# One loop over pairs of experts on TensorE that starts at expert 0 and not at expert 2

### Which function is being tuned?

```python
def moe(h, w_router, b_router, w_gate_up, b_gate_up, w_down, b_down):
    xf = h.reshape(t, d)
    logits = xf @ w_router + b_router
    top_v, top_i = lax.top_k(logits, TOP_K)          # TOP_K = 4 of 32
    gates = jax.nn.softmax(top_v, axis=-1)
    ...                                              # rows sorted by expert, in blocks
    def expert_block(args):
        xb, eid = args
        gu = xb @ w_gate_up[eid] + b_gate_up[eid]    # 1024 -> 2 * 1024
        gate = jnp.minimum(gu[:, :D_FF], SWIGLU_LIMIT)
        up = jnp.clip(gu[:, D_FF:], -SWIGLU_LIMIT, SWIGLU_LIMIT)
        glu = gate * jax.nn.sigmoid(gate * SWIGLU_ALPHA)
        return ((up + 1.0) * glu) @ w_down[eid] + b_down[eid]   # 1024 -> 1024
    out = lax.map(expert_block, (x_blocks, block_expert))
    y = zeros.at[row_tok].add(out * row_gate[:, None])

x = x + hybrid_mixer(rmsnorm(x), ...)
x = x + moe(rmsnorm(x), ...)
return rmsnorm(x, norm_final_g)
```

### What does the change do?

TensorE's loop begins at expert 0, so experts 0 and 1 are no longer written out. What was special to them becomes semaphores that hold for each pass (the halves of x, the uses of a chunk's quarters and half) or a block under a branch: the scatter of an even expert now exists twice, with a start of the sums and without. The first refills no longer raise their chunk's semaphore part by part: they count on one common semaphore, GpSimd waits for all of them, through the first chunk of expert 3, and then raises each chunk's semaphore once. The turning of the gates of all experts moves from between expert 0's first two chunks into the block for expert 4, with its copy on VectorE, and the start of the sums moves to expert 5.

```diff
-PE_FROM, PE_TO = 2, E - 2
+PE_FROM, PE_TO = 0, E - 2
...
-            slots[expert_slot(it, j)] += IN_PARTS.get(g, 1)
+            slots[expert_slot(it, j)] += IN_PARTS.get(g, 1) if g < RING else 1
...
-                            load(it, j, it, slice(p * CHUNK // parts, (p + 1) * CHUNK // parts))
+                            load(it, j, it, slice(p * CHUNK // parts, (p + 1) * CHUNK // parts), s_refill if g >= RING else None)
...
             pool.wait_ge(s_moved, 2)
-            pool.sem_inc(s_slot[expert_slot(2, 1)], 16)
+            pool.wait_ge(s_refill, 16 * (sum(parts for g, parts in IN_PARTS.items() if g >= RING) - 1))
+            for g in IN_PARTS:
+                if g >= RING:
+                    pool.sem_inc(s_slot[expert_slot(*LOAD_ORDER[g])], 16)
...
+            place_gates(0, slot1[:, :])
+            dve.tensor_copy(gates_t..., gates... .broadcast_to([P, TT, SPLITS, E])).then_inc(s_gtk, 1)
-            place_gates(0, slot1[:, :])
-            dve.wait_ge(s_gt, 1)
-            dve.tensor_copy(gates_t[:, :, :], bank[6][:, 0:T]...).then_inc(s_gtk, 1)
...
                 if isinstance(it, int) and it == COUNT_AT:
+                    dve.wait_ge(s_gt, 1)
+                    dve.tensor_copy(gates_t[:, :, :], bank[3][:, T:2 * T]...).then_inc(s_gtk, 1)
                     place_extras()
...
-                    if isinstance(it, int) and it == 0 and k == 2:
-                        pe.wait_ge(s_xt, 1)
+                    if isinstance(it, InLoop) and k == 2:
+                        pe.wait_ge(s_xt, number(it) * 2 + 2)
...
-            def scatter(it):
-                pe.wait_ge(s_z, number(it) + 1)
-                first = isinstance(it, int) and it == 0
-                if first:
-                    pe.wait_ge(s_gtk, 3)
-                    pe.wait_ge(s_more, 1)
+            def add_scattered(it, first):
                 for t in range(TT):
                     for nn in range(2):
                         r = slice(nn * SLOTS, (nn + 1) * SLOTS)
-                        for c in column_parts(it):
-                            ins = mm(y_ps[t][nn][:, c], p_t_of(it)[r, t * P:(t + 1) * P], z[r, c],
-                                     start=first, stop=False, skip_group_check=True)
-                        ins.then_inc(s_y, 1)
+                        mm(y_ps[t][nn][:, :], p_t_of(it)[r, t * P:(t + 1) * P], z[r, :],
+                           start=first, stop=False, skip_group_check=True).then_inc(s_y, 1)
+
+            def scatter(it):
+                pe.wait_ge(s_z, number(it) + 1)
+                if isinstance(it, InLoop) and it.odd == 0:
+                    with pe.If(it.first == 0):
+                        pe.wait_ge(s_more, 1)
+                        add_scattered(it, True)
+                    with pe.If(it.first > 0):
+                        add_scattered(it, False)
+                else:
+                    add_scattered(it, False)
 
             def products(it, following):
...
-                if known == 0:
-                    pe.wait_ge(s_xt_a, 1)
-                else:
-                    pe.wait_ge(s_xt, number(it) + 1)
+                pe.wait_ge(s_xt, number(it) * 2 + (1 if isinstance(it, InLoop) else 2))
                 gate_up(it, 0, range(4))
-                if known == 0:
-                    turn_gates4()
                 turn_gates(it)
...
                         (count_extras, fill_table)[it.odd]()
-                        if it.odd == 0:
-                            start_sums()
+                        (turn_gates4, start_sums)[it.odd]()
...
-            for it in range(PE_FROM):
-                products(it, it + 1)
             with pe.Fori(PE_FROM, PE_TO, 2) as first:
```

More of the change, by code:

```diff
@@ L211, in build @@
         z = at("z", [P, HALF], 8192 + 2048)
-        gates4 = at("gates4", [P, TT, SPLITS, E], 8192 + 2048)
         act, gu_b = row((("act", [P, F // P, SLOTS], f32), ("gu_b", [P, 2, 4, SLOTS], f32)), 16384, 20480)
@@ L328, in build @@
         s_slot = [sem(f"slot{i}_loaded") for i in range(RING)]
+        s_refill = sem("first_refills_parts_loaded")
         s_used = sem("chunk_used")
@@ L408, in build @@
         s_xT_a = sem("first_x_half_turned")
-        s_xt_a = sem("first_x_t_half_ready")
         s_xr = sem("x_row_ready")
@@ L538, in _, with load @@
                 sp.dma_start(ring[mix_slot(c)][:, :], src).then_inc(s_slot[mix_slot(c)], 16)
-            def load(it, j, e, c=slice(0, CHUNK)):
+            def load(it, j, e, c=slice(0, CHUNK), done=None):
                 at_c = slice(j % 2 * CHUNK + c.start, j % 2 * CHUNK + c.stop)
@@ L545, in load @@
                     src = w_expert[ds(e, 1), j // 2, :, at_c].rearrange("e p n -> p (e n)")
-                sp.dma_start(ring[expert_slot(it, j)][:, c], src).then_inc(s_slot[expert_slot(it, j)], 16)
+                sp.dma_start(ring[expert_slot(it, j)][:, c], src).then_inc(s_slot[expert_slot(it, j)] if done is None else done, 16)
             def load_fours():
@@ L924, in evacuate @@
                 sigmoid(it, 0)
-                if isinstance(it, int) and it == 0:
-                    act_e.wait_ge(s_gt, 1)
                 keep_gate_up(it, 1)
@@ L1014, in link @@
                 dve.wait_ge(s_dve, steps[0])
+            dve.sem_inc(s_gur, 1)
             made = [0]
@@ L1419, in keep_turned @@
                                   bank[3][:, :].rearrange("p (f a s) -> p a f s", f=4, a=2),
-                                  g.broadcast_to([P, 2, 4, SLOTS]), ALU.mult).then_inc(s_xt, 1)
+                                  g.broadcast_to([P, 2, 4, SLOTS]), ALU.mult).then_inc(s_xt, 2)
             for i in range(2):
@@ L1427, in _ @@
                                   cols[:, COL_FFN:COL_FFN + KT].rearrange("p (a f s) -> p a f s", a=2, s=1)[:, :, f, :]
-                                  .broadcast_to([P, 2, 2, SLOTS]), ALU.mult).then_inc((s_xt_a, s_xt)[i], 1)
-            dve.tensor_copy(gates4[:, :, :, :], gates[:, :, :].rearrange("p t (a e) -> p t a e", a=1)
+                                  .broadcast_to([P, 2, 2, SLOTS]), ALU.mult).then_inc(s_xt, 1)
+            place_gates(0, slot1[:, :])
+            dve.tensor_copy(gates_t[:, :, :].rearrange("p t (a e) -> p t a e", a=SPLITS), gates[:, :, :].rearrange("p t (a e) -> p t a e", a=1)
                             .broadcast_to([P, TT, SPLITS, E])).then_inc(s_gtk, 1)
-            place_gates(0, slot1[:, :])
-            dve.wait_ge(s_gt, 1)
-            dve.tensor_copy(gates_t[:, :, :], bank[6][:, 0:T].rearrange("e (t p) -> e t p", t=TT)).then_inc(s_gtk, 1)
             dve.wait_ge(s_cnt, 1)
@@ L1468, in activate_half @@
                                   .broadcast_to([P, 2, 4, SLOTS]), ALU.add).then_inc(s_gur, 1)
-                dve.wait_ge(s_gur, it * 2 + (h + 1))
+                dve.wait_ge(s_gur, it * 2 + (h + 2))
                 dve.tensor_scalar(gu_b[:, 0, :, :], gu_b[:, 0, :, :], LIMIT, None, ALU.min).then_inc(s_gl, 1)
@@ L1494, in activate @@
                 if isinstance(it, int) and it == COUNT_AT:
+                    dve.wait_ge(s_gt, 1)
+                    dve.tensor_copy(gates_t[:, :, :], bank[3][:, T:2 * T].rearrange("e (t p) -> e t p", t=TT)).then_inc(s_gtk, 1)
                     place_extras()
@@ L1926, in turn_gates4 @@
                 for t in range(TT):
-                    ins = nc.tensor.transpose(bank[6][:, t * P:(t + 1) * P],
-                                              gates4[:, t, :, :].rearrange("p a e -> p (a e)"), ident[:, :])
+                    ins = nc.tensor.transpose(bank[3][:, T + t * P:T + (t + 1) * P], gates_t[:, t, :], ident[:, :])
                 ins.then_inc(s_gt, 1)
@@ L1979, in gate_up @@
                                  start=k == 0, stop=k == KT - 1)
-                    if isinstance(it, int) and it == 0 and j < 2:
+                    if isinstance(it, InLoop) and it.odd == 0 and j < 2:
                         if kk < 3:
                             ins.then_inc(s_quarter, 1)
-                    elif isinstance(it, int) and kk == 1 and (it == 0 or (it, j) == (1, 0)):
+                    elif isinstance(it, InLoop) and kk == 1 and (it.odd == 0 or j == 0):
                         ins.then_inc(s_half, 1)
@@ L1986, in gate_up @@
                     ins.then_inc(s_used, 1)
-            def column_parts(it):
-                n = 2 if isinstance(it, int) and it == 1 else 1
-                return [slice(i * HALF // n, (i + 1) * HALF // n) for i in range(n)]
             def down(it, j, ks):
@@ L2003, in down @@
                     for a in range(2):
[L2004 to L2007, removed]
+                        ins = mm(bank[0][a * SLOTS:(a + 1) * SLOTS, :], act_of(it)[:, k, :], w[:, kk, a, :],
+                                 start=k == 0, stop=k == KT - 1)
+                    if isinstance(it, InLoop) and it.odd == 0 and kk == 1:
                         ins.then_inc(s_half, 1)
@@ L2018, in turn @@
                 pe.wait_ge(s_guk, number(it) * 2 + (h + 1))
```

(23 more changed lines are left out.)

### Where does the old version spend its time?

The page is one execution under the profiler, slowest core; times in us unless marked ns, Lnnn a source line. Parts: engine busy times, 40 slices in busy tenths (PEclk is TensorE's granted clock), DMA queues, the critical chain, the costliest instruction groups (busy, mean ns, idle before and its releaser), DMA issues.

```text
span 1015.5 us, 12847 instructions
## 1 busy us (share of the span) xinstructions
PE 995.3 (98%) x5004; PEld 417.3 (41%) x5004; DVE 286.4 (28%) x699; ACT 151.3 (15%) x320; POOL 13.7 (1%) x30
## 2 busy tenths in 40 slices
PE   9999999999999999999999999998999999999997
PEld 8899734333333333333333333332333333333334
DVE  4998522222221222222221122212222222122122
ACT  2421311111111111111111111111111111111112
POOL 2010000000000000000000000000000000000000
PEclk9999999999999999999999999999999999999999
DMA  9986999999999999999999999999999999999996
GB/s 365 424 365 272 384 415 414 426 431 429 427 427 432 434 430 431 430 432 440 439 429 436 429 439 429 436 431 427 429 432 434 427 432 430 432 425 429 429 418 275
DMA packets 23511, 423.88 MB, mean 417 GB/s; under 512 B 2872, under 2 KB 3520, under 8 KB 8000
## 3 DMA queue, kind: packets, MB, share of 16 engines
q1 hardware_dynamic: 22464, 422.09, 97.6%
q10 hardware_dynamic: 1024, 1.47, 0.4%
HBM read 422.51 MB, written 1.05 MB: 417 GB/s over the span
## 4 chain that ended last, share of the span: by engine, by line
PE 87%; DMA 11%; SPq 1%; issue 0%; ACT 0%; POOL 0%; DVE 0%; ACTq 0%; PEldq 0%; DVEq 0%; POOLq 0%
PE bank L1978 38%; PE bank L2005 19%; PE y L2049 5%; DMA ring<-in_w_expert 5%; PE bank L1837 5%; PE bank L1604 4%; DMA ring<-in_w_fours 4%; PE bank L2023 3%; DMA ring<-in_w_down_last 3%; PE y L1778 2%; PE bank L1913 2%; PE bank L1675 1%; PE bank L1611 1%; PE bank L2029 1%; PE bank L2105 1%; PE y L1597 1%
## 5 line engine op out<-in xcount | busy, mean ns | idle before, releaser
L1978 PE MATMUL bank<-ring,x_t 128*64 128x512 f32 x1984 | 447.3, 597 | 0.2 <-DVE x_t L1425 0.2
L1978 PEld LDWEIGHTS bank<-ring,x_t 128*64 128x64 f32 x1984 | 134.2, 137 | 262.4 <-issue 259.7
L2005 PE MATMUL bank<-ring,act 128*64 128x512 f32 (+1 forms) x968 | 223.0, 592 | 6.5 <-DMA ring<-in_w_expert 3.6
L1465 DVE TENSOR_TENSOR gu_b<-bank,bias_t 128x512 f32<-128x512 f32 x64 | 44.2, 691 | 322.7 <-PE bank L2023 322.6
L2005 PEld LDWEIGHTS bank<-ring,act 128*64 128x64 f32 x968 | 67.2, 137 | 131.5 <-issue 131.2
L911 ACT COPY gu_sb<-bank 128x512 f32<-128x512 f32 x64 | 37.5, 586 | 222.7 <-PE bank L1978 222.7
L1418 DVE TENSOR_TENSOR x_t<-bank,cols 128x512 f32<-128x512 f32 x30 | 20.8, 692 | 165.2 <-PE bank L1913 165.2
L2049 PE MATMUL y<-z,p_t 64*128 64x512 f32 (+1 forms) x248 | 59.7, 601 | 0.0
L1837 PE MATMUL bank<-x_sb,p_row 128*64 128x512 f32 x248 | 58.5, 592 | 0.0
L1404 DVE TENSOR_SCALAR p_row<-slot,rank,rstd 128x64 f32<-128x64 f32 x62 | 16.6, 310 | 147.7 <-PE bank L2029 147.7
L915 ACT ACTIVATE act<-gu_b 128x256 f32<-128x256 f32 x62 | 25.8, 417 | 191.0 <-DVE gu_b L1471 191.0
(11 more groups left out here) (304 smaller groups left out, 551.0 us busy)
## 6 DMA issues: line engine op xcount, KB each, us to landing
ring<-in_w_expert SPq DMA_DIRECT2D x48, 4096.0 KB, 25.1
ring<-in_w_expert SPq DMA_DIRECT2D x33, 2048.0 KB, 14.9
ring<-in_w_expert SPq DMA_DIRECT2D x16, 1024.0 KB, 8.1
ring<-in_w_in SPq DMA_DIRECT2D x4, 2048.0 KB, 26.0
ring<-in_w_down_last SPq DMA_DIRECT2D x10, 512.0 KB, 19.6
ring<-in_w_out SPq DMA_DIRECT2D x2, 2048.0 KB, 27.4
ring<-in_w_expert SPq DMA_DIRECT2D x8, 512.0 KB, 4.8
ring<-in_w_down_last SPq DMA_DIRECT2D x3, 1024.0 KB, 35.1
```

Of the source, the lines that this page charges most:

```text
L1465: dve.tensor_tensor(gu_b[:, :, :, :], bank[2][:, :].rearrange("p (f a s) -> p a f s", a=2, f=4), bias_t[:, :, 4 * h:4 * h + 4, ds(e, 1)] . ...
L1978: ins = mm(bank[h][a * SLOTS:(a + 1) * SLOTS, :], x_t_of(it)[:, k, :], w[:, kk, a, :], start=k == 0, stop=k == KT - 1)
L2005: ins = mm(bank[0][a * SLOTS:(a + 1) * SLOTS, c], act_of(it)[:, k, :], w[:, kk, a, c], start=k == 0, stop=k == KT - 1)
```

### How long did it take before?

| what | value |
|---|---|
| median of three runs | 1017.21 us |
| span of the profiled execution | 1015.5 us |
| TensorE (PE) busy | 995.3 us, 98% |
| VectorE busy | 286.4 us, 28% |
| ScalarE busy | 151.3 us, 15% |
| moved by DMA | 423.88 MB, mean 417 GB/s |
| share of the chain that ended last | PE 87%, DMA 11% |
| granted TensorE clock | 9 tenths or more in every slice |

### What happened to the run time?

The edit hardly moved the run time (+0.25%).

The changed kernel took 1019.72 us (median of nine runs, 1018.57 to 1021.20) against 1017.21 us: ratio 1.0025, 95% interval 1.0017 to 1.0034. It is slower by 2.5 us.

What follows compares the result with a forecast made beforehand. Loads of the experts' weights were taken to bound the kernel. Middle losses vanish in 6.6 us of waits, leaving expert 0's net of -0.4 to +0.5 us: 1017.2 us expected, between 1015.9 and 1018.8.

Steps and rivals of the forecast that it cites:

- What TensorE loses in the middle is given back at the waits for loads: Through the long middle: TensorE's gains or losses are given back at three late waits, 6.6 us in all.
- The branch ahead of the scatter: At each even expert's scatter, behind the wait for z: if 0.2 us, fifteen cost 3 us, taken up by 6.6 us of waiting.
- Expert 0's start moves by -0.4 to +0.5 us: At expert 0: gate turning removed, at most 0.44 us; loop entry and register waits added, about 0.15 us allowed.
- The common semaphore makes no new wait: At expert 2: seven chunks, 14.7 MB, land by 166 us, ahead of its start at 178.30 us, so no new wait.
- The strongest way to a slower kernel is that TensorE's instructions arrive late at expert 0, for 1019.7 us: At expert 0, entering the loop or jumping over blocks: 2.5 us never given back, 1019.7 us; any slower outcome had chance 0.15.
- Only two things move the end, the start of the freeing of chunks and a stall that runs the transfers dry: At the kernel's end: only when expert 0 starts freeing chunks (transfers at 346 GB/s there) or a long stall matters; no size.

### Why was the prediction wrong?

The main cause first. The change made TensorE's program some 530 instructions shorter ahead of the last two experts, and so moved them within the 16 KB blocks in which that program is loaded by DMA. One such load then ran beside the last store, on a DMA engine that the store needs too, and SyncE's wait for the stores grew from 2.3 to 3.9 us. Code that never runs shows it. On one chip, the changed kernel took 1019.71 us with 256 instructions of it, a whole block, and 1017.96 us with 20; the kernel before took 1016.94 us there, and 1019.03 us with 236. The two shifts, 1.8 and 2.1 us, are most of the 2.5 us measured.

- **"What TensorE loses in the middle is given back at the waits for loads": right for TensorE, and for the transfers only from about 300 us on.** The branch ahead of the scatter was priced at a guessed 0.2 us for each of fifteen even experts. It showed 0.28 us at fourteen, 3.9 us in all, and TensorE's waits for the streamed weights fell from 6.6 to 2.6 us. Expert 30 began at 954.77 us and before at 954.67. What TensorE lost ahead of 281 us the transfers did not get back, as told below.
- **"Expert 0's start moves by -0.4 to +0.5 us": right.** The wait ahead of its first product grew from 0.15 to 0.24 us, and the time from that product to the second chunk's first fell from 4.17 us (127.75 - 123.58) to 3.95 us (126.96 - 123.01).
- **"The common semaphore makes no new wait": right.** Expert 2 starts without one, and with that part of the change alone the kernel took 1016.94 us against 1017.04.
- **"The strongest way to a slower kernel is that TensorE's instructions arrive late at expert 0, for 1019.7 us": the right size by luck, in the wrong place.** Its 2.5 us came from no row. TensorE waited for no instructions there. The loads of its program cost time at the end, through the DMA engines, with TensorE itself done or waiting for weights.
- **"Only two things move the end, the start of the freeing of chunks and a stall that runs the transfers dry": this is the step that failed.** A third does: what else the DMA engines carry in the last microseconds. The sum counted instructions as time on TensorE alone and had no term for their loading, 0.25 MB of 424. But a transfer is over when the slowest of its 16 engines is, a program load of 16 KB held one engine for 0.97 us, and behind the last store no work is left that could cover that. By the traces the step was also too narrow in placing the shortness of room at expert 0 alone: the transfers still waited for TensorE at 281 us.

The Trainium skill, "Runtime: NRT & Kernel Launch", section "Instruction fetch mechanics", calls the cost of crossing a 16 KiB boundary "one DMA tail-bump, mostly hidden". The trace agrees for the nine loads up to 162.5 us, to which no wait of TensorE is put down; at the end it was 1.6 us behind the last store.

The remainder is what the place of the program leaves. With its last experts at the old place in the block the changed kernel was 1.0 us above the kernel before, ratio 1.0008 with an interval of 0.9999 to 1.0017; with half a block of padding, and with the old turning of the gates executed again, the ratios were 1.0015 and 1.0013, with intervals above 1. In all five traces with the changed program the last store is issued 0.65 to 1.7 us later than the 1012.44 us of the kernel before; in the other two with the old program it is 0.1 and 0.25 us earlier. Part of this is that expert 0 starts at 122.9 to 123.8 us in these executions, with no order between the two programs. No run takes this apart, but the traces show two parts of it.

The first arises at 281 us. There SyncE still waits for TensorE before each load, so the transfers are short of room as at expert 0. The load that is issued at 281.03 us in both traces comes 157.45 us behind the start of expert 0 before (123.58 us) and 158.02 us behind it after (123.01 us). SyncE waits 9.4 us for TensorE ahead of it before, and 10.5 us after. The 0.57 us fit two scatters behind the new branch, at experts 2 and 4, 0.28 us each; the turning of the gates, moved from expert 0 to expert 4, lies ahead of this load in both. The load and the rate of the transfers, before and then after:

```profile
281.03 0.33 SPq L566 DMA_DIRECT2D ring<-in_w_expert  x1
280.00:305.00 25.00, 24.84 (x118) 8.55 (x116) 5.75 (x15) 3.55 (x7) 0.00 (x0) 1.00 1.00 423
...
281.03 0.33 SPq L565 DMA_DIRECT2D ring<-in_w_expert  x1
280.00:305.00 25.00, 24.84 (x118) 8.54 (x116) 5.75 (x15) 3.55 (x7) 0.00 (x0) 1.00 0.99 416
```

The three traces with the old program moved 423 to 427 GB/s there, the five with the changed one 406 to 416. Counted from the start of expert 0 and averaged over the 16 engines, the last piece of the weights lands at 881.4 to 881.5 us in the three and at 881.8 to 882.2 us in the five, 0.3 to 0.8 us later. The slower first refills, 315 to 360 GB/s from 128 to 132 us in the five traces against 392 to 402 in the three, are not this loss: from 150 to 180 us the five moved 424 to 427 GB/s against 415 and 416, some 0.3 MB more, which makes up most of it, and neither the common semaphore nor the missing pause makes them slow, as the two runs showed.

The second part is the spread of the 16 engines over the last weights. From 960 us to the last of them it changed by more than 0.15 us only at the first piece behind a load of the program, in all eight traces: by +1.55 us at 995.8 us in the changed kernel, by +1.4 at 992.6 us in the one 20 instructions longer, by -0.2 at 992.6 us in the kernel before, and at the other loads by something in between or not at all. Why a load delays the slowest engine in one run and not in another stays open. The branches themselves and VectorE's new order were not tried alone.

### What carries over to other kernels?

When a change makes a program longer or shorter, what follows moves within the blocks in which it is loaded, and a difference of a few tenths of a per cent can be that alone. Pad the program with code that never runs, to the old place and by a whole block, before such a difference is put down to the change. Look at the last store in the trace: a queue named "instruction" beside it, and a tail at a sixteenth of the rate, say that one DMA engine had something else to carry. And look up to what moment the transfers wait for the engine that uses their data: what that engine loses until then, by the traces up to 281 us here, is not given back at a later wait.

### What did the runs show of the hardware that was not expected?

- A load of TensorE's program is a single packet of 16,384 bytes that took 0.95 to 1.3 us in the trace after, on one of the 16 DMA engines; SyncE's wait for the last store of 256 KB, 2.3 us without one, was 3.8 to 4.1 us with one beside it (the three traces that have it).
- The traces held 15 such loads before, 13 after, 14 after with 256 instructions added and 16 before with 236 added, so one for some 256 instructions. While the loop ran, from 220 to 955 us, none came in seven of the eight traces, and a single one, at 518.4 us, in that of the changed kernel with 128 instructions added.
- A branch behind a wait that ends just in time is seen: 0.28 us at each of fourteen scatters. No other branch of the loop shows in the list of TensorE's waits.
